# Weight reloads of a two-layer hybrid trunk, asked for by ScalarE instead of SyncE

## The diff under test

ScalarE's program gets the branch for `w` jobs, with the same waits and the same transfer, and SyncE's loses it. The list of jobs and its order stay as they are.

```diff
@@ scalar_program, after the branch for "bTe"
+                elif kind == "w":
+                    l, r_, nm = tiles[a]
+                    if l == 0 and r_ == 0:
+                        continue
+                    kc, n, off = plan[nm]
+                    for x in w_free[a]:
+                        lk, lc, la = last_use[(tiles[x][1], tiles[x][2])]
+                        act.wait_ge(*at(lk, lc, la))
+                        if tiles[x][0] == 0 and tiles[x][1] == 0:
+                            j = st_of[(0, tiles[x][2])]
+                            act.wait_ge(d_ws[j % N_WSEM], 16 * (j // N_WSEM + 1))
+                    if l == 0:
+                        j = st_of[(0, nm)]
+                        act.wait_ge(d_ws[j % N_WSEM], 16 * (j // N_WSEM + 1))
+                    else:
+                        j = cast_no[(l, nm)]
+                        act.wait_ge(d_bg[j % 4], 16 * (j // 4 + 1))
+                    e.dma_start(out=wr[:, w_off[a]:w_off[a] + kc * n],
+                                in_=bass.AP(wb_h, l * total + off, [[kc * n, 128], [1, kc * n]])
+                                ).then_inc(w_there(a)[0], 16)
@@ sync_program, after the branch for "xst"
-                elif kind == "w":
...
-                    e.dma_start(out=wr[:, w_off[a]:w_off[a] + kc * n],
-                                in_=bass.AP(wb_h, l * total + off, [[kc * n, 128], [1, kc * n]])
-                                ).then_inc(w_there(a)[0], 16)
```

## What the kernel has to compute

```python
def hybrid_layer(x, valid, pos, rel_bias, g_pre, w_in, conv_w, sinks, w_branch, w_out, g_post):
    h = rms_norm(x, g_pre)
    proj = h @ w_in                                  # (B, Lp, 1024) @ (1024, 8448)
    (aq, ak, av, ag, rq, rk, rv, rg, cb, cc, cx, cg, merge) = jnp.split(proj, _split_points(), axis=-1)
    ya = sliding_window_attention(aq, ak, av, sinks, rel_bias, valid) * jax.nn.silu(ag)
    yr = retention(rq, rk, rv, valid, pos) * jax.nn.silu(rg)
    yc = short_conv_mixer(cb, cc, cx, conv_w, valid) * jax.nn.silu(cg)
    branches = jnp.stack([ya, yr, yc], axis=2)                      # (B, Lp, 3, 512)
    branch_out = jnp.einsum('blgc,gcd->blgd', branches, w_branch)    # (B, Lp, 3, D)
    gates = jax.nn.sigmoid(merge.reshape(B, Lp, N_BRANCH, D_MODEL))
    mixed = jnp.sum(gates * branch_out, axis=2) @ w_out
    return x + rms_norm(mixed, g_post).astype(x.dtype)
```

## Baseline

| | before |
|---|---|
| time, median of 3 | 2719.25 us (2717.96 to 2934.74) |
| the profiled execution's own time | 2714.66 us |
| its span, slowest core | 2713.0 us (cores 2693.9 to 2713.0) |
| TensorE busy | 2629.0 us (97%) |
| VectorE busy | 1893.9 us (70%) |
| ScalarE busy | 965.8 us (36%) |
| GpSimd busy | 700.5 us (26%) |
| chain that ended last | PE 87%, DVE 5%, DMA 5%, issue 2%, ACT 0% |
| hardware queue q1 | 327720 packets, 523.51 MB, 65.8% of 16 DMA engines |

### One profiled run, no edit

One profiled execution on the slowest core, in us unless ns is written; L12 is line 12 of the kernel. 1 busy time (PEld: TensorE's weight loads), 2 busy tenths in 40 slices (PEclk: granted clock), 3 DMA queues, 4 the chain that ended last, 5 costly groups with the idle time before them and its releaser, 6 DMA issues.

```text
span 2713.0 us, 54096 instructions; the slowest of 8 cores (2693.9 to 2713.0 us)
## 1 busy us (share of the span) xinstructions
PE 2629.0 (97%) x15496; PEld 1264.1 (47%) x15496; DVE 1893.9 (70%) x5206; ACT 965.8 (36%) x2059; POOL 700.5 (26%) x666
## 2 busy tenths in 40 slices
PE   5899999999999899999999999999999999999997
PEld 2455545445454444444444444444444444444443
DVE  4767858577585685957769585785857678585775
ACT  2444435243342333323343242333324233342322
POOL 1014133231333213233121322322233231323300
PEclk9899999999999999999999999999999999999999
DMA  9979878879799977768758686887858787686673
GB/s 197 222 191 236 250 176 215 245 194 233 199 218 242 223 229 203 205 207 216 214 185 214 198 235 205 230 236 202 199 190 231 217 216 232 200 192 217 184 218 120
DMA packets 345383, 572.12 MB, mean 211 GB/s; under 512 B 220992, under 2 KB 222024, under 8 KB 338568
## 3 DMA queue, kind: packets, MB, share of 16 engines
q1 hardware_dynamic: 327720, 523.51, 65.8%
q0 software_dynamic: 17376, 45.16, 11.7%
HBM read 507.10 MB, written 78.71 MB: 216 GB/s over the span
## 4 chain that ended last, share of the span: by engine, by line
PE 87%; DVE 5%; DMA 5%; issue 2%; POOL 0%; SPq 0%; DVEq 0%; ACT 0%; ACTq 0%; POOLq 0%
PE ps L974 58%; PE ps L1151 10%; PE ps L1164 8%; PE ps L1001 4%; DMA x<-x 2%; PE ps L1020 1%; PE ps L1052 1%; DVE f L1679 1%; DMA wr<-w_packed 1%; PE ps L988 1%; PE ps L1036 1%; DMA kt<-krT 1%; DVE h L1391 1%; DMA k<-k 1%; DVE f L1410 1%
## 5 line engine op out<-in xcount | busy, mean ns | idle before, releaser
L974 PE MATMUL ps<-hT,wr 128*128 128x512 bf16 x7808 | 1776.4, 381 | 13.1 <-DVE f L1679 10.4
L974 PEld LDWEIGHTS ps<-hT,wr 128*128 128x128 bf16 x7808 | 745.5, 98 | 879.4 <-issue 38.6
L1257 ACT ACTIVATE k<-ps 128x512 bf16<-128x512 f32 x384 | 228.4, 595 | 676.2 <-PE ps L974 670.1
L1679 DVE SCALAR_TENSOR_TENSOR f<-k,ps 128x512 f32<-128x512 bf16 x384 | 255.2, 684 | 173.5 <-PE ps L1151 170.5
L1531 DVE CUSTOM_DVE_ANT_0 f<-ps,bias,nsink 128x256 f32<-128x256 f32 (+2 forms) x520 | 214.6, 468 | 130.2 <-PE ps L1020 126.9
L1846 POOL TENSOR_TENSOR f<-f 128x512 f32<-128x512 f32 (+1 forms) x128 | 154.8, 1210 | 510.9 <-DVE f L1679 510.8
L1829 POOL TENSOR_SCALAR f<-u,wcv 128x512 f32<-128x512 bf16 x56 | 87.5, 1562 | 675.5 <-DVE u L1466 673.9
L1269 ACT ACTIVATE p<-f,ast 128x256 bf16<-128x256 f32 (+2 forms) x520 | 216.4, 488 | 96.9 <-DVE ast L1531 96.7
L1164 PE MATMUL ps<-wr,mx 128*128 128x512 bf16 x1024 | 228.9, 379 | 1.6 <-DVE mx L1699 1.6
L1244 ACT ACTIVATE f<-ps 128x512 f32<-128x512 f32 (+1 forms) x204 | 114.6, 570 | 209.9 <-PE ps L974 209.7
L1858 POOL TENSOR_TENSOR mx<-f 128x512 bf16<-128x512 f32 x120 | 161.4, 1345 | 66.5 <-DVE f L1679 57.8
(11 more groups left out here) (178 smaller groups left out, 2759.1 us busy)
## 6 DMA issues: line engine op xcount, KB each, us to landing
wr<-w_bf SPq DMA_DIRECT2D x285, 512.0 KB, 5.8
wr<-w_bf SPq DMA_DIRECT2D x120, 768.0 KB, 6.0
wr<-w_bf SPq DMA_DIRECT2D x45, 1024.0 KB, 6.5
wr<-w_bf SPq DMA_DIRECT2D x120, 384.0 KB, 5.4
x<-x SPq DMA_DIRECT2D x64, 512.0 KB, 7.9
x<-xs SPq DMA_DIRECT2D x64, 512.0 KB, 6.6
xs<-x SPq DMA_DIRECT2D x32, 512.0 KB, 8.3
out<-x SPq DMA_DIRECT2D x32, 512.0 KB, 6.5
```

The source lines that it names most:

```text
L974: ins = e.matmul(ps[slot[0]][:, 0:c.W], lhsT=w[:, k, col:col + 128], rhs=x[:, k, 0:c.W], start=(k == 0), stop=(k == 7))
L1257: e.activation(out=k[:, 0:c.W], in_=ps[slot[0]][:, 0:c.W], func=AF.Tanh, scale=0.5).then_inc(done["tme"], 1)
L1679: e.scalar_tensor_tensor(out=fb[f[0]][:, 0:n], in0=k[:, 0:n], scalar=1.0, in1=ps[slot[0]][:, 0:n], op0=ALU.add, op1=ALU.mult).then_inc(don ...
```

## Expected

The prediction took TensorE to bound the kernel, busy 2629.0 of 2713.0 us. Its terms, -4 for transposes, +8 for evictions behind issues and +5 for the stores, made about +9 us on 2719: 2728 us, range 2712 to 2768.

## Timing with the edit

Run time went up by 3.2%.

The changed kernel takes 2808.49 us (median of 4 runs, from 2797.48), the kernel before 2718.87 us beside it: a ratio of 1.0317 (95% interval 1.029 to 1.0344), slower by some 86 us (3.17% of 2718 us; the two medians are 89.6 us apart). The forecast was 2728 us, with 2768 us as its upper bound.

The account below looks back on a forecast made before the run.

Parts of the forecast that it names:

- -4 for transposes: TensorE's waits for DMA transposes: no longer behind reloads in SyncE's queue, they win 4 us, of some 8 at most.
- +8 for evictions behind issues: ScalarE's PSUM evictions, delayed 0.3 us, sometimes 1 to 2, behind reload issues: 8 us more on TensorE.
- The 10 us from which the prediction let the waits on evictions rise: TensorE's exposed waits on evictions before the change, about 10 us, predicted to rise to perhaps 15 to 20.
- +5 for the stores: Layer 0, second chunk: reloads waiting for the first chunk's bf16 stores hold up ScalarE's evictions; 5 us reach TensorE.
- The rival's number, 2804 us: Issues on ScalarE near 1 us in bursts, 0.15 us of TensorE lost per issue: 2804 us; slower by over 2%: 0.11.
- 7.9 us for transposes: TensorE's waits before the change for a transposed kt that SyncE asked for: 7.9 us in all.

## Looking back

### Why the prediction was wrong

Forecast: 2728 us, +9, with reloads on ScalarE costing little. Measured: 2808.49 us against 2718.87, a ratio of 1.0317 (1.029 to 1.0344). The side was right, the size was off by ten, and the main step that failed is the one with the sign wrong.

- **"-4 for transposes": the step that failed.** The prediction held that DMA transposes would gain by standing no longer behind reloads in one queue. They lost. In one queue a transpose waits only for what was asked for before it. In two, it shares each engine with every reload that comes while it runs: in one place of the changed kernel's trace the engines started 203 packets of 256 bytes for transposes beside 176 packets of about 4 KB for weights in the same 2 us, and 900 to 990 once the weights were through. With one reload on its way at its issue a transpose landed after 5.9 us in the mean, 4.6 before. Transposes that took over 10 us went from 6 to 30 of 260 per core, and on the slowest core TensorE's waits for a transposed p (the attention weights) from 0.5 to 52.3 us. This is the main cause, some 60 to 80 of the 86 us. What shows it: with every transpose done on TensorE, reloads on ScalarE cost 8 us more than reloads on SyncE in the mean of the cores (ratios 1.0257 and 1.0249 to the kernel before); with ScalarE's issues and waits but the weights left in SyncE's queue the kernel was 20 to 25 us above the kernel before; and with weight packets a quarter as long the loss after the first DMA transpose fell from 78 to 42 us on the same cores, even with issues on ScalarE that cost four times as much in sum.
- **"+8 for evictions behind issues": too much, as a cost of the change.** The 570 issues took 327 ns each in the median, as on SyncE, and ScalarE went on idling 703 us for TensorE ahead of one group of its evictions. With every transpose on TensorE the issues cost it nothing after the second chunk. The 10 us from which the prediction let the waits on evictions rise were waits on VectorE's; they were 6.5 us afterwards. All this holds for the 205 us that the issues took in sum: with each reload split into two issues of shorter packets they took about 800 us, TensorE waited for ScalarE's evictions, and it was 31 us further behind before any DMA transpose ran.
- **"+5 for the stores": right in kind, half in size.** Reloads of the second chunk wait for stores of the first. On ScalarE one such wait of 13.7 us held an exp, and there TensorE lost 8 to 14 us by core, 11 in the mean. With the 38 reloads of the second chunk back on SyncE that delay was gone and the ratio was 1.0277.
- **The rival's number, 2804 us, was met, its mechanism was not.** It had issues near 1 us each making evictions late in all 16 chunks. Issues stayed at 0.33 us, and from 130 to 780 us of the span TensorE lost nothing at all.
- **What the sum left out.** The rows of waits say what a transfer costs now, 7.9 us for transposes; they don't say how much slack it has. Once transposes of p landed after 6.1 us in the median and 21.1 at worst (5.2 and 13.9 before), TensorE stood before 13 of them, where it had stood before one. Two transposes of h that landed after 22 and 39 us stopped VectorE for 23.5 us, and TensorE waited 6.7 and 12.3 us for products of VectorE behind them. The granted clock, which fell to 1.2 GHz behind long stalls, went from 0.991 to 0.982 in the mean, and TensorE's busy time grew by 13 us for the same matmuls.

The Trainium skill, "DMA: Bandwidth & Descriptors", section "Issuing engines are not separate DMA queues", says that DMAs of several engines interleave on the same 16 DMA engines, and that issuing from more engines saves issue time only. The trace agrees on the interleaving; here the saved issue time bought nothing, and transposes interleaved with the reloads of a second queue cost most of the 3%.

Open: no run kept SyncE's transposes and ScalarE's reloads in one queue, so the share of the loss that comes from reloads being asked for at other times, no longer held up behind SyncE's other waits, is not split off by a run. The traces leave it little room: 1.36 reloads were on their way at a transpose's issue before and 1.38 after, and at equal numbers the transpose took longer. In the kernel with packets a quarter as long half of the loss stayed; how much of that is ScalarE's own lateness, and how much of the gain is the packets' length and how much the slower asking (1.20 reloads on their way), was not measured.

### What to carry to other kernels

A transfer that is short, made of small packets and awaited soon (a DMA transpose) should stay in the same queue as the bulk stream around it: here a second queue with long packets slowed it, and no row of the first profile showed by how much. Holding the bulk stream back while it runs might do as well; that was not tried. Ask of a move between queues not only who issues and who waits, but who shares the engines with whom afterwards, and how much slack the fast transfers have. A wait for a slow store does not belong on an engine that also evicts PSUM (11 us here); 570 issues of a third of a microsecond did no harm on an engine that was busy 34% of the time.

### What the runs showed of the hardware

- Two hardware queues with work were served about packet for packet, whatever their packets' size: 212 of 256 bytes beside 191 of 4096 bytes in 2 us, 203 beside 176 in the 2 us before.
- Issuing a DMA transpose held SyncE's queue 1.2 us as a rule, and longer in places where earlier transfers of that queue had not landed: 6.75 us at 956 us of the changed kernel's span, and up to 13.8 us for a transpose of h.
- The time of an issue did not go by the bytes: 0.33 us for a reload of 384 KB to 1 MB (128 rows of 3 to 8 KB), 0.50 us for a copy of 16 KB from DRAM to DRAM (128 separate rows of 128 bytes), 0.63 us for half a reload (128 partitions of two pieces each). These are medians.
